# Low parts moved from GpSimd to VectorE at three seams of a hybrid decoder step, with product order, banks and unread products changed around them

## The reference, cut to what the change touches

A two-layer decoder step for 512 prompt tokens and 32 sample tokens (544 columns), in float32, width 1024.

## Time and profile before

| what | us |
|---|---|
| median of 3 runs (lowest, highest) | 1360.8 (1360.73, 1361.55) |
| the profiled execution, its own time | 1361.71 |
| its span in the profile | 1359.9 |
| busy: PE / DVE / ACT / POOL | 1335.1 / 813.0 / 600.0 / 721.4 |
| share of PE in the chain that ended last | 94% |
| PE's wait before its first matmul (line 1734) | 9.9 |
| PE's waits in the pair of products behind the layer norm (line 1785), for the high parts mh | 3.2 |
| PE's wait before the first scores (line 1944), for acc of line 1528 | 1.8 |

### The profile page before, as it was taken

One profiled execution on the slowest core, in us unless ns is written; L12 is line 12 of the kernel. 1 busy time (PEld: TensorE's weight loads), 2 busy tenths in 40 slices (PEclk: granted clock), 3 DMA queues, 4 the chain that ended last, 5 costly groups with the idle time before them and its releaser, 6 DMA issues.

```text
span 1359.9 us, 26961 instructions
## 1 busy us (share of the span) xinstructions
PE 1335.1 (98%) x11378; PEld 1257.5 (92%) x11378; DVE 813.0 (60%) x1245; ACT 600.0 (44%) x1020; POOL 721.4 (53%) x504
## 2 busy tenths in 40 slices
PE   7999899999999999999999999999999999999998
PEld 7877499999999999999999977778999999999997
DVE  6688757554545453767666666665675454545534
ACT  5211456443434443444566644542464434343432
POOL 3322343587878785434232444420438888887831
PEclk9999999999999999999999999999999999999999
DMA  5654412233232323332111587760222222232222
GB/s 218 187 180 131 134 63 76 84 104 99 92 100 95 99 93 130 140 108 64 39 36 55 185 306 298 269 247 14 81 93 94 93 94 94 94 93 94 93 93 67
DMA packets 108360, 160.79 MB, mean 118 GB/s; under 512 B 7697, under 2 KB 93969, under 8 KB 102993
## 3 DMA queue, kind: packets, MB, share of 16 engines
q1 hardware_dynamic: 100688, 116.57, 26.7%
q0 software_dynamic: 7168, 41.95, 8.2%
q10 hardware_dynamic: 384, 0.55, 0.2%
HBM read 146.28 MB, written 4.03 MB: 111 GB/s over the span
## 4 chain that ended last, share of the span: by engine, by line
PE 94%; DVE 2%; DMA 1%; POOL 1%; ACT 1%; issue 0%; SPq 0%; DVEq 0%; POOLq 0%; ACTq 0%
PE ps L1734 33%; PE ps L1867 21%; PE ps L1855 19%; PE ps L1999 5%; PE ps L1772 2%; PE ps L2052 2%; PE ps L2096 2%; PE ps L1785 1%; PE ps L2171 1%; DMA kp<-cache_kpe,rows 1%; PE ps L2042 1%; PE ps L2087 0%; PE ps L2106 0%; POOL wl L596 0%; PE ps L2113 0%
## 5 line engine op out<-in xcount | busy, mean ns | idle before, releaser
L596 POOL TENSOR_TENSOR wl<-raw,wh 128x512 fp32r<-128x512 f32 (+2 forms) x249 | 430.9, 1733 | 419.4 <-ACT wh L727 419.2
L727 ACT ACTIVATE wh<-raw 128x512 fp32r<-128x512 f32 (+2 forms) x253 | 192.4, 762 | 358.1 <-PE ps L1734 167.3
L596 POOL TENSOR_TENSOR wl<-wuv,wh 128x512 fp32r<-128x512 f32 x104 | 134.3, 1303 | 48.5 <-ACT wh L727 48.5
L1867 PE MATMUL ps<-mh,wl 128*128 128x272 f32 x768 | 158.6, 288 | 0.0
L1867 PE MATMUL ps<-mh,wh 128*128 128x272 f32 x768 | 158.6, 288 | 0.0
L1867 PE MATMUL ps<-ml,wh 128*128 128x272 f32 x768 | 158.3, 288 | 0.0
L1734 PE MATMUL ps<-xh,wh 128*128 128x272 f32 x704 | 148.3, 292 | 10.0 <-DVE xl L1111 9.9
L1734 PE MATMUL ps<-xh,wl 128*128 128x272 f32 x704 | 145.4, 289 | 0.0
L1734 PE MATMUL ps<-xl,wh 128*128 128x272 f32 x704 | 145.1, 288 | 0.0
L1734 PEld LDWEIGHTS ps<-xh,wh 128*128 128x128 f32 x704 | 110.5, 189 | 14.9 <-POOL wl L596 9.8
L1867 PEld LDWEIGHTS ps<-ml,wh 128*128 128x128 f32 x768 | 120.3, 188 | 0.0
(11 more groups left out here) (317 smaller groups left out, 3006.0 us busy)
## 6 DMA issues: line engine op xcount, KB each, us to landing
raw<-w_up SPq DMA_DIRECT2D x32, 1024.0 KB, 5.4
raw<-w_down SPq DMA_DIRECT2D x32, 1024.0 KB, 5.1
raw<-w_pw SPq DMA_DIRECT2D x11, 1024.0 KB, 6.5
shifted<-ext SPq DMA_DIRECT2D x96, 66.5 KB, 2.1
raw<-w_o SPq DMA_DIRECT2D x4, 1024.0 KB, 5.2
raw<-w_dq SPq DMA_DIRECT2D x3, 1024.0 KB, 5.3
raw<-w_uq SPq DMA_DIRECT2D x4, 768.0 KB, 4.5
diag<-diags SPq DMA_DIRECT2D x6, 384.0 KB, 3.6
```

Of the source, the lines that this page charges most:

```text
L596: pf.tensor_tensor(weight(wl, u), weight_raw(u), f32(weight(wh, u)), ALU.subtract).then_inc(w_lo, 1)
L727: af.activation(weight(wh, u), weight_raw(u), ACT.Copy).then_inc(w_hi, 1)
L1867: m = tf.matmul(acc_of(u)[:, h, :], w[:, k, :], a[:, k0 + k, h * HALF:(h + 1) * HALF], start=(k0 == 0 and k == 0 and n == 0), stop=(k0 > 0 ...
```

```diff
--- before.py
+++ after.py
@@ -47,6 +47,8 @@
 LATER = 3
 WIDE = 96
 LAG = 4
+ML_POOL = DC - 2
+WARM = 12
 STAT_AFTER = {2: (0, 2), 3: (1, 3), 4: (4,), 5: (5,), 6: (6,), 7: (7,)}
 NH = 8
 ROPE = 64
@@ -401,7 +403,7 @@
             return ap.rearrange("p (a b) -> p a b", a=2)
 
         def bank_of(u):
-            return 4 if u == 2 else 2 * (units[u].out % 2)
+            return {2: 4, 3: 6}.get(u, 2 * (units[u].out % 2))
 
         def acc_of(u):
             return ps[:, bank_of(u):bank_of(u) + 2, 0:HALF]
@@ -626,9 +628,7 @@
                 for j in range(DC):
                     low(LD[layer] + j)
 
-            low(0)
-            pool.wait_ge(w_lo, 2)
-            low(2)
+            pool.wait_ge(w_lo, 3)
             low(3)
             pool.wait_ge(w_lo, 4)
             pf.memset(qs[64:128, KC, :, :], 0.0).then_inc(zeros, 1)
@@ -653,7 +653,7 @@
                 pf.tensor_tensor(acc2[:, :], acc2[:, :], sq[:, (DC + n) % 2, :], ALU.add).then_inc(sq_used, 1)
             low(2 * DC)
             low(2 * DC + 1)
-            for c in range(DC):
+            for c in range(ML_POOL):
                 pool.wait_ge(hi, DC + c + 1)
                 pf.tensor_tensor(ml[:, c, :], v[:, c, :], f32(mh[:, c, :]), ALU.subtract).then_inc(lo, 1)
             for u in range(2 * DC + 2, ML[0]):
@@ -747,7 +747,7 @@
                               scale=1.0 / dim).then_inc(root, 1)
 
             def rotate(u):
-                for k in range(2 if u == QR[0] else 4):
+                for k in range(3 if u == QR[0] else 4):
                     to, of = slice(32 * k, 32 * k + 32), slice(32 * (k ^ 1), 32 * (k ^ 1) + 32)
                     copied = u in (U_KR, QR[0])
                     a = t0[of, :] if copied else ps[of, 2 * (u % 2):2 * (u % 2) + 2, 0:HALF]
@@ -769,14 +769,14 @@
                     act.wait_ge(s_x[c // 2], 16)
                 split_hi(xh[:, c, :], x[:, c, :], V("g_mix0", c))
             for c in range(DC):
+                if c == 2:
+                    ahead(0)
                 square(x[:, c, :])
-            ahead(0)
+            ahead(1)
             root_of(D)
             act.wait_ge(s_con, 16)
             for c in range(DC):
-                if c == 0:
-                    ahead(1)
-                elif c < DC - 1:
+                if 0 < c < DC - 1:
                     squares_after(c - LATER)
                     ahead(2 * c)
                 gate_()
@@ -915,8 +915,7 @@
                 low_rank(c)
 
             def rotary_turn(n):
-                if n > 0:
-                    ahead(QR[n])
+                ahead(QR[n])
                 act.wait_ge(cos_out, n + 1)
                 rotate(QR[n])
 
@@ -985,7 +984,6 @@
             af.activation(v_new[:, :], ps[0:NS, 5, 0:KL], ACT.Copy).then_inc(kcopy, 1)
             root_in()
             af.activation(rstd[:, 0:4 + NS], ps[:, 6, 0:4 + NS], ACT.Sqrt, bias=eps[:, 0:1], scale=1.0 / QL).then_inc(root, 1)
-            ahead(QR[0])
             rotary_split(0)
             project(0)
             ahead(PROJ[0])
@@ -1145,12 +1143,21 @@
             link(df.memset(ext[:, :, 0:HIST], 0.0))
             link(df.memset(invd[:, :], 1.0 / D))
             dve.wait_ge(s_vec, 16)
+
+            def first_low(u):
+                if u > 0:
+                    dve.wait_ge(w_lo, u)
+                dve.wait_ge(w_hi, u + 1)
+                df.tensor_tensor(weight(wl, u), weight_raw(u), f32(weight(wh, u)), ALU.subtract).then_inc(w_lo, 1)
+
+            first_low(0)
             for c in range(DC):
+                if c == 2:
+                    first_low(1)
                 low(xl[:, c, :], x[:, c, :], xh[:, c, :], V("g_mix0", c))
-            dve.wait_ge(w_lo, 1)
-            dve.wait_ge(w_hi, 2)
-            df.tensor_tensor(weight(wl, 1), weight_raw(1), f32(weight(wh, 1)), ALU.subtract).then_inc(w_lo, 1)
             for c in range(DC):
+                if c == 2:
+                    first_low(2)
                 add_square(c == 0)
             reciprocal()
             dve.wait_ge(s_hist, 16)
@@ -1301,8 +1308,7 @@
             root_()
             df.reciprocal(rs[:, :], rs[:, :]).then_inc(rs_out, 1)
             dve.wait_ge(mean_mm, 1)
-            for c in range(2):
-                centred(c)
+            centred(0)
 
             def normed_v(c):
                 df.tensor_tensor(v[:, c, :], v[:, c, :], RSTD, ALU.mult).then_inc(y_in, 1)
@@ -1311,8 +1317,12 @@
             for c in range(DC):
                 dve.wait_ge(sq_src, DC + c + 1)
                 normed_v(c)
-                if c + 2 < DC:
-                    centred(c + 2)
+                if c + 1 < DC:
+                    centred(c + 1)
+            dve.wait_ge(lo, DC + ML_POOL)
+            for c in range(ML_POOL, DC):
+                dve.wait_ge(hi, DC + c + 1)
+                df.tensor_tensor(ml[:, c, :], v[:, c, :], f32(mh[:, c, :]), ALU.subtract).then_inc(lo, 1)
             nlo[0] += DC
             hi_(DC)
 
@@ -1486,8 +1496,7 @@
                 dve.wait_ge(cos_out, 1)
                 dve.sem_inc(freed, 1)
                 df.tensor_tensor(sq[:, 0, :], t0[:, :], cos, ALU.mult).then_inc(dve_at, 1)
-                for k in (2, 3):
-                    df.tensor_copy(t1[32 * k:32 * k + 32, :], t0[32 * (k ^ 1):32 * (k ^ 1) + 32, :]).then_inc(rot, 1)
+                df.tensor_copy(t1[3 * 32:4 * 32, :], t0[2 * 32:3 * 32, :]).then_inc(rot, 1)
                 dve.wait_ge(rot, nrot[0])
                 df.tensor_tensor(t1[:, :], t1[:, :], sin, ALU.mult).then_inc(dve_at, 1)
                 own(2)
@@ -1709,7 +1718,9 @@
 
             def begin(u):
                 pe.wait_ge(w_lo, u + 1)
-                if units[u].out > 2:
+                if u == 3:
+                    pe.wait_ge(root, 1)
+                elif units[u].out > 2:
                     pe.wait_ge(freed, units[u].out - 1)
 
             def product(u, ah, al, fresh=False, cols=None, norm_at=None, early_at=None, low_at=None):
@@ -1803,10 +1814,22 @@
                     m = part(u + 1, k, both + ((wh, al),))
                 m.then_inc(mm, 1)
 
-            product(0, xh, xl, True)
-            product(1, xh, xl, norm_at=6)
+            def first_product(u, ah, al):
+                begin(u)
+                for k in range(DC):
+                    pe.wait_ge(hi, k + 1)
+                    for n, (w, a) in enumerate(((wh, ah), (wl, ah), (wh, al))):
+                        if n == 2:
+                            lo_()
+                        for h in range(2):
+                            m = tf.matmul(ps[:, bank_of(u) + h, 0:HALF], weight(w, u)[:, k, :], a[:, k, h * HALF:(h + 1) * HALF],
+                                          start=(k == 0 and n == 0), stop=(k == DC - 1 and n == 2))
+                m.then_inc(mm, 1)
+
+            first_product(0, xh, xl)
+            product(1, xh, xl)
             for c in range(1, DC):
-                product(2 * c, xh, xl, early_at=2 if c == EARLY + LATER else None)
+                product(2 * c, xh, xl, norm_at=1 if c == 1 else None, early_at=2 if c == EARLY + LATER else None)
                 product(2 * c + 1, xh, xl)
                 if c == 2:
                     root_()
@@ -1842,6 +1865,9 @@
             spread(MEAN, sm[:, :, 0]).then_inc(mean_mm, 1)
             pe.wait_ge(rs_out, 1)
             spread(RSTD, rs).then_inc(rs_mm, 1)
+            begin(U_PW2 + 1)
+            for n in range(WARM):
+                tf.matmul(ps[:, bank_of(U_PW2 + 1), 0:HALF], weight(wh, U_PW2)[:, n % DC, :], xh[:, n % DC, 0:HALF], start=True, stop=True)
             product_pair(U_PW2, mh, ml)
             for c in range(2, DC):
                 product(U_PW2 + c, mh, ml)
```

## The result

The changed kernel took 1363.8 us (median of 22 runs, 1362.9 to 1364.5) against 1361.3 us for the kernel before in the same runs (1360.3 to 1363.1): slower, by a ratio of 1.0016, 95% interval 1.0010 to 1.0022.

The account below looks back on a forecast made before the run. TensorE, busy for 98% of the span, was taken to set the end, so only its few waits could give. Gains of about 1.6, 0.7 and 0.6 us summed to 2.9 us: 1357.9 us, between 1356.3 and 1360.2.

Parts of the forecast that it names:

- the other two places: Layer norm and rotary addition: TensorE's waits there were forecast to shrink by 0.7 and about 0.6 us.
- the first stage: First units: TensorE starts 1.8 us earlier, no longer needing x's low part, less a new wait; about 1.6 us gained.
- 0.2 us of waiting for the sums of squares: Unit 2: one more low part ahead of the sums makes TensorE wait about 0.2 us.
- the rotary turn: Before the scores: the collision moves from DVE's addition onto the cosine product; about 0.6 of 1.8 us of waiting goes.
- the layer norm: TensorE's idle 2.61 us and half clock there: up to 1.2 us gained if the clock stays up, else nothing; 0.7 taken.
- counter case: Sums of squares or ACT's third copy come late, unit 3 stalls, half clock lasts longer: 1363.8 us; slower given 0.07.
- the unread products: Layer norm: matmuls filling TensorE's idle 2.61 us; up to 1.2 us gained if the clock stays up, nothing if it falls.
- the forecast 4.7: Layer norm: 32 to 38 matmuls remain behind the last high part, some 4.7 us at full clock.

## Why the prediction was wrong

**The main cause.** The kernel lost because TensorE, 2.0 us earlier at its first matmul, ran into a wait of 3.21 us before unit 4 and then, in the profiled execution, into half clock for another 1.6 us. The last row of unit 3 still came 1.4 us earlier than before, the first of unit 4 (the gate unit of chunk 2) 2.0 us later, and with the half clock the tap products behind unit 5 (TensorE's part of the convolution) came 3.6 us later. The wait is for VectorE's gates of chunk 1 (the product of unit 2 with the norm's scale), which free the third bank; they came 4.5 us later than before. With the gates moved ahead of the tap multiplies (VectorE's part of the convolution, for the sample tokens), the high part of unit 3 put back behind the norm's root, and the fourth weight block put ahead of the shifts (the transfers that lay out the gated output for the tap products), no wait was left there, and an early start of 1.6 us, with the other two places, made the kernel 0.18% faster than before (interval 0.09% to 0.27%).

**The step that failed: the first stage, forecast at -1.6 us, measured +3.6.** The prediction carried TensorE's early start through the whole first stage, less 0.2 us of waiting for the sums of squares. It saw that unit 3 would have had to wait for freed banks, that its new banks spared it that, and went no further: it put the wait before unit 4 at nothing and gave no reason. But unit 4 has the same kind of wait. Unit 4 asks for three freed banks, although it writes those of unit 0, because the program counts freed units and does not name them. The third is freed by the gates of chunk 1, and VectorE's order puts the tap multiplies and the reduction of chunk 0 ahead of them. Before, the gates ended at 33.87 us and unit 4 came at 36.6: 2.7 us to spare. The early start used 1.4 of that, and the change itself delayed the gates by 4.53, which the prediction did not add up (1.4 and 4.5 less 2.7 is the wait of 3.2):

- 1.15 us came through the sums of squares. The low part of unit 2 stands among VectorE's additions and waits for its weight block, which landed at 16.0 us. The forecast wait of 0.2 us of TensorE for these sums was 0.42; the gates behind them got the whole delay.
- 1.30 us came from the sigmoid's table. With the high part of unit 3 ahead of the root, nothing was left between root and sigmoid on ScalarE, and the load of 1.28 us stood behind the wait for the gates. With the high part put back alone, the load went back to 26.4 us and TensorE's wait fell from 3.2 to 2.0 us.
- 2.07 us came from a collision. The four tap multiplies, each with both inputs in SBUF, took 1.42 us in all before and 3.49 with GpSimd's low part of unit 4 beside them. Those of chunk 1 took 3.00 us in the kernel before, beside a low part that began at 38.00 us, so the price could be read there. The prediction named this kind of collision for the rotary turn and did not look for it here. The Trainium skill, "SBUF — State Buffer", section "Who interferes with whom", says that a VectorE instruction with two SBUF inputs contends with a GpSimd instruction that reads SBUF; the trace agrees, by these numbers.

**A second wait stood behind the first.** With only the gates moved, the wait before unit 4 was gone, but in the profiled execution TensorE stood 4.1 us before unit 6, whose weight block is queued behind the shifts of chunk 0, and so behind the gated output of chunk 0. The median then was 1361.9 us, against 1362.0 for the kernel before. That execution was one of two long ones of twelve, its block took 9.1 us to land where the changed kernel's took 6.7, and how large the second wait is in the others is not shown. With the high part of unit 3 put back as well the kernel took 1360.9 us (ratio 0.9995, 0.9986 to 1.0004), and with the block also issued ahead of the shifts 1359.1 (0.9982, 0.9973 to 0.9991); the two intervals overlap. There the early start kept 1.1 us up to the layer norm, of the 1.6 forecast. That a second wait stands behind the first was not in the prediction. Its counter case was that the sums of squares, or ScalarE's third copy, come later than the wait they replace, with a stalled unit 3 and more half clock, for 1363.8 us. The sums did come later and a unit did stall, but unit 4 and mostly for other reasons; that the figure is the measured one to a tenth is luck.

**The layer norm, forecast at -0.7 us, measured -0.8.** The size was right, but the reason given did not hold: the unread products were to give the gain if the clock stayed up, and nothing was to be gained if it fell. In the changed kernel the clock fell all the same (rows of 0.66 us from 172.3 to 175.7), and the gain came. From spreading the scale to the product behind the pair it was 19.7 us before and 18.9 in the changed kernel, and without the unread products 18.7. Over the six profiles with them it was 18.7 where the clock stayed up and 18.9 to 19.1 where it fell for some 3.5 us. Even with the clock up, 5.1 us and not the forecast 4.7 remained behind the last high part, so about 1.0 us and not 1.2 was to be had. ScalarE's high parts come one in 1.42 us in any case, and the first 0.15 us earlier than before by the earlier scaling (3.61 us behind the spreading, against 3.76). The low parts on VectorE had little to give: GpSimd's last one ended at 177.35 us before, a microsecond ahead of the row that read it (178.41). The rest of the gain goes with the half clock, which lasted some 6 us before and at most 3.7 in all seven profiles of the changed layer norm. Why it was longer before stays open: that is a single profile.

**The rotary turn, forecast at -0.6 us, measured -0.5.** The mechanism was right: the collision of VectorE and GpSimd moved from the last addition (1.80 to 0.73 us) onto the cosine product (0.73 to 1.76), while ScalarE made its three copies in 2.02 us. The sine product, which needs these copies, began 3.14 us behind the start of the turn and not 2.56; the 1.07 us gained at the addition less these 0.58 are the 0.5 by which the wait before the scores fell, from 1.8 to 1.3. With the first stage put back alone, the layer norm and the rotary turn left the kernel at 1361.1 us against 1362.0 (ratio 0.9995, 0.9987 to 1.0004).

## What to carry to other kernels

When an engine that sets the end is to start earlier, follow every wait that it meets behind the new start, one unit after another, to the engine that releases it, and compare the slack there with the gain plus all that the change adds to that engine's program; here 2.7 us of slack met 1.4 us of gain and 4.5 us of delay. Look at what stands in order ahead of the releasing instruction and not only at its inputs: a table load behind a wait, small work of the last chunk, a weight block queued behind data transfers. A gain at the start of a kernel counts only from the point where no later wait depends on something that did not move with it.

## What the runs showed of the hardware

The place of an automatic table load is worth a look in any edit of ScalarE's order: the same load of 1.28 us stood in idle time (25.74) with one copy between root and sigmoid, and behind the semaphore wait (29.69) without it. What decides it is not shown: at the layer norm, too, nothing stands between the root and SiLU, and there the load of 1.28 us came ahead of the wait (165.44, SiLU at 167.89). The Trainium skill, "ScalarE: Activation LUTs", section "What ACT_TABLE_LOAD costs", gives about 1283 ns for the load, and the rows agree; a drain of about 1380 ns, which it adds, does not show: the sigmoid began 0.02 us behind the load.

The half clock behind a wait of a few microseconds is not the same in each execution. Behind the 3.21 us before unit 4 TensorE ran some 3.4 us at half clock; in the run without the unread products it stood 3.20 us at the same place, and no row of 0.66 us followed. That 1.6 us of the loss is therefore a number of the profiled execution, while the wait itself is in both. The half clock at the first matmuls differs as well: it lasted to 11.7 us in the changed kernel and to 14.0 in that other run, whose tap products began at 52.02 us, 3.4 later than before. At the layer norm, with 12 matmuls in the idle time, the rows slowed 6.5 us behind the spreading of the scale in three profiles and not at all in three; without them they slowed after 5.2 us (the kernel before) and 5.4. The three with a fall are those where the clock had also fallen behind a wait in the first stage; why is not shown.
